# mLSTM decays read from SBUF instead of made by TensorE, and the last output gate's projection moved into the attention steps

### What is the reference?

```python
u = rms_norm(h, attn_pre_norm)
c_q, c_kv, k_rope, m_q, m_k, m_v, m_o, m_i, m_f = split_cols(u @ w_in)
qk = silu(causal_dwconv(concat(m_q, m_k), conv_w, conv_b))       # 4 heads of 128
# mLSTM, stabilised, per head: f = log_sigmoid(m_f + bias), b = cumsum(f)
d  = where(tril, b[:, None] - b[None, :] + (m_i + bias)[None, :], -inf)
s  = (q @ k.T) * exp(d - m_j)
hm = (s @ v) / max(|s.sum(-1)|, exp(-m_j))
mlstm_out = sigmoid(m_o) * rms_norm(hm, mlstm_norm)
mla_out   = causal_mla(...)                                       # softmax attention
h = h + rms_norm(concat(mla_out, mlstm_out) @ w_out, attn_post_norm)
```

### What does the change do?

The decays are no longer made by TensorE. GpSimd stores the four rows r to DRAM, loads each back to all 128 partitions (four transfers of 256 KB), and adds the causal mask to every block of 128 columns in a second tile. ScalarE's exponential reads these tiles: the columns before the diagonal block from the plain copy, the diagonal block from the masked one, so two instructions for a unit in place of one, apart from each head's first unit. A unit then needs one score bank; the units go round banks 2, 0 and 1, and bank 6 is left free. `mo3` is no longer one of the dense projections: it is made in four quarters of six matmuls as fills of the steps 2, 4, 8 and 9, into bank 6, and its slab comes after that of `exp0`. Slab conversions of the attention move from steps 3 and 9 to steps 8 and 12, the fills v2 and v3 move one step ahead, the tanh of the last gate from step 10 to 12. The selectors that VectorE set and the split of r are gone.

```diff
-DENSE = [f"m{c}{h}" for h in range(ML_H) for c in "qko"]
+DENSE = [f"m{c}{h}" for h in range(ML_H) for c in "qko"][:-1]
...
-EXPANSIONS = {0: "qpe0", 1: "qpe1", 3: "v0", 5: "v1", 7: "v2", 8: "v3", 10: "kn0", 11: "qn0", 13: "kn1", 14: "qn1",
+EXPANSIONS = {0: "qpe0", 1: "qpe1", 3: "v0", 5: "v1", 6: "v2", 7: "v3", 10: "kn0", 11: "qn0", 13: "kn1", 14: "qn1",
...
-GATE_TANH = {4: 2, 10: 3}
+LAST_GATE_AT = (2, 4, 8, 9)
+GATE_TANH = {4: 2, 12: 3}
 FILLS = {"first": ({step: (key, 0, KD) for step, key in EXPANSIONS.items()}
+                   | {step: ("mo3", 2 * n, 2 * n + 2) for n, step in enumerate(LAST_GATE_AT)}
...
-FIRST_CONVERT = {3: "exp0", 9: "exp1", 22: "exp2"}
+FIRST_CONVERT = {8: "mo3", 12: "exp1", 22: "exp2"}
...
-SCORE_BANKS = {"ml": (0, 1, 2, 6), "mla": (0, 1, 2), "df": (0, 1, 2, 6), "fx": (0, 1)}
+SCORE_BANKS = {"ml": (2, 0, 1), "mla": (0, 1, 2), "df": (0, 1, 2, 6), "fx": (0, 1)}
...
+            pool.wait_ge(sem.r_done, 1)
+            pool.dma_start(decay_rows, tiles[0:ML_H, PROB]).then_inc(sem.decay_stored, 16)
+            pool.wait_ge(sem.decay_stored, 16)
...
+            for h in range(ML_H):
+                pool.dma_start(decays(h), decay_rows[h].partition_broadcast(P)).then_inc(decay_loaded[h], 16)
+            pool.wait_ge(sem.square_loaded, 16)
+            for h in range(ML_H):
+                pool.wait_ge(decay_loaded[h], 16)
+                if h == ML_H - 1:
+                    pool.wait_ge(sem.operand_lo, SPLIT_NO[CONV[6]] + 1)
+                nc.gpsimd.tensor_tensor(early[:, DECAYS_MASKED[h]].rearrange("p (i k) -> p i k", k=P), decays(h).rearrange("p (i k) -> p i k", k=P),
+                                        square[:, 1:2].to_broadcast([P, ST, P]), ALU.add).then_inc(sem.decay_masked, 1)
...
             def ml_score(n, h, i):
                 w = (i + 1) * P
                 o = claim(("score", "ml", n, 0))
...
-                pe.matmul(o[:, 0:w], arena[:, SEL, h * P:(h + 1) * P], arena[:, ROWS, 0:w], start=True, stop=False)
-                pe.matmul(o[:, i * P:w], ident_r, mask_r, start=False, stop=True).then_inc(sem.score_ready, 1)
-                o = claim(("score", "ml", n, 1))[:, ml_products(i)]
-                three(o, pair(QH + h, QL + h, cols_=slice(i * P, w)), pair(KH + h, KL + h, cols_=slice(0, w)),
+                    pe.wait_ge(sem.operand_lo, SPLIT_NO[CONV[2 * h + 1]] + 1)
+                three(o[:, 0:w], pair(QH + h, QL + h, cols_=slice(i * P, w)), pair(KH + h, KL + h, cols_=slice(0, w)),
                       True, True).then_inc(sem.score_ready, 1)
...
             def ml_exp(n, h, i, j):
                 w = (i + 1) * P
-                o = full(act, ("score", "ml", n, 1 if i < ST // 2 else 0))
+                if i == 0:
+                    act.wait_ge(sem.decay_masked, h + 1)
                 if n >= 2:
                     act.wait_ge(sem.gated, n - 1)
-                nc.scalar.activation(tiles[:, PROB + exp_slot("ml", n, 0), 0:w], o[:, 0:w], ACT.Exp,
-                                     bias=neg_m[:, i * ML_H + h:i * ML_H + h + 1]).then_inc(sem.exp_done, 1)
+                bias, e = neg_m[:, i * ML_H + h:i * ML_H + h + 1], PROB + exp_slot("ml", n, 0)
+                if i:
+                    nc.scalar.activation(tiles[:, e, 0:w - P], decays(h)[:, 0:w - P], ACT.Exp, bias=bias)
+                nc.scalar.activation(tiles[:, e, w - P:w], early[:, DECAYS_MASKED[h], w - P:w], ACT.Exp, bias=bias).then_inc(sem.exp_done, 1)
...
-                    if name == "mo3":
-                        near_bias()
                     out_gate(i // 3)
...
+            near_bias()
             dve.wait_ge(sem.gate_cols_done, 1)
...
             def first_taken(key):
-                if key[:3] == "qpe":
+                if key == "mo3":
+                    out_gate(ML_H - 1)
+                elif key[:3] == "qpe":
                     qpe_taken(key)
```

More of the change, by code:

```diff
@@ L65 @@
 CONV = [f"m{c}{h}" for h in range(ML_H) for c in "qk"]
-DENSE = [f"m{c}{h}" for h in range(ML_H) for c in "qko"]
+DENSE = [f"m{c}{h}" for h in range(ML_H) for c in "qko"][:-1]
 PHASES = [("mv", 4), ("rg", 1), ("cq0", 1), ("cq1", 1), ("ckv", 1)] + [(key, 1) for key in DENSE] + [
-          ("exp0", 1), ("exp1", 1), ("exp2", 1), ("out1", KD), ("glu_rest", 2 * KF1 - 4), ("down1", 3 * KD), ("proj", 2), ("ple", KD),
+          ("exp0", 1), ("mo3", 1), ("exp1", 1), ("exp2", 1), ("out1", KD), ("glu_rest", 2 * KF1 - 4), ("down1", 3 * KD), ("proj", 2), ("ple", KD),
           ("dq0", 1), ("dk0", 1), ("dv", 4), ("dq1", 1), ("dk1", 1), ("dq2", 1), ("dk2", 1), ("dq3", 1), ("dk3", 1),
@@ L101 @@
                   ("gate_bias", 2), ("b_f_2", 1), ("lam", 4), ("eps", 1), ("eps_down", 1), ("one", 1),
-                  ("inv_freq", 1), ("sign", 1), ("half_pi", 1), ("zero", 1), ("pick", 8), ("pick_ml", 4)]:
+                  ("inv_freq", 1), ("sign", 1), ("half_pi", 1), ("zero", 1), ("pick", 8)]:
     COLS[_name] = NCOLS
@@ L136 @@
 U0 = [0, KD, 3 * KD, 4 * KD, 5 * KD]
-SPLITS = ([f"mv{t}" for t in range(ST)] + ["kpe0", "kpe1", "r"] + CONV[0:2] + ["cq0", "cq1", "ckv"] + CONV[2:]
+SPLITS = ([f"mv{t}" for t in range(ST)] + ["kpe0", "kpe1"] + CONV[0:2] + ["cq0", "cq1", "ckv"] + CONV[2:]
           + ["qpe0"] + [f"v{t}" for t in range(ST)] + ["kn0", "qn0", "kn1", "qn1", "qpe1", "kn2", "kn3", "qn2", "qn3"] + ["p0", "p1"]
@@ L149 @@
 HEADS = {"ml": ML_H, "mla": MLA_H, "df": DF_H, "fx": FX_H}
-PER_UNIT = {"ml": (2, 1), "mla": (1, 1), "df": (2, 2), "fx": (1, 1)}
+PER_UNIT = {"ml": (1, 1), "mla": (1, 1), "df": (2, 2), "fx": (1, 1)}
 def units_of(g):
@@ L239 @@
 MIX_HI, MIX_LO, SET = 0, 8, 16
-QH, QL, KH, KL, VH, VL, ROWS, SEL, BIAS = (SET + n for n in (0, 4, 8, 12, 16, 20, 24, 26, 12))
+QH, QL, KH, KL, VH, VL, BIAS = (SET + n for n in (0, 4, 8, 12, 16, 20, 12))
 A_QPE, A_KPE_H, A_KPE_L = (SET + 25, SET + 29, SET + 8, SET + 12), SET + 27, SET + 28
@@ L244 @@
 ML_KEPT, ML_SQ = (4, 5, 6, 7), (12, 13, 14, 11)
+DECAYS, DECAYS_MASKED = (6, 14, SET + 24, SET + 26), (4, 13, 5, 3)
 POS, TURNS = 15, 7
@@ L280 @@
 PROB, MO, TMP, SSUM, SQ, RSTD, NTILES = 0, 4, 8, 10, 11, 13, 14
-SECOND_FILL_BANK, SECOND_FILLS = 6, ("qpe3", "kn3", "qn3", "mlnorm0", "mlnorm2", "fk2", "fk3", "oa1", "oa3", "oa5", "oa7")
+SECOND_FILL_BANK, SECOND_FILLS = 6, ("mo3", "qpe3", "kn3", "qn3", "mlnorm0", "mlnorm2", "fk2", "fk3", "oa1", "oa3", "oa5", "oa7")
 PT_BANKS, STAT_BANK = {"ml": (3, 4), "mla": (3, 4), "df": (3, 4), "fx": (2, 3, 4)}, 7
-SCORE_BANKS = {"ml": (0, 1, 2, 6), "mla": (0, 1, 2), "df": (0, 1, 2, 6), "fx": (0, 1)}
[L284 to L287, removed]
+SCORE_BANKS = {"ml": (2, 0, 1), "mla": (0, 1, 2), "df": (0, 1, 2, 6), "fx": (0, 1)}
 CTX_BANKS = {"ml": (5,), "mla": (5,), "df": (5,), "fx": (5,)}
@@ L306, in at_head @@
     return h if step >= lag and (step - lag) % ST == 0 and 0 <= h < HEADS[a] else None
-def ml_products(i):
-    first = S // 2 if i < ST // 2 else 0
-    return slice(first, first + (i + 1) * P)
 def first_turn(it):
@@ L344, in fill @@
             use(key, own, filled, (sem.part_kept, m + 1))
+        elif key == "mo3":
+            use(key, own, slab(key), (sem.gate_in, ML_H))
         elif key == "gates2":
@@ L368, in attention @@
                 n = SCORE0[a] + per * u + j
[L369 to L380, removed]
+                free = (sem.gated, u + 1) if a == "ml" else (sem.exp_done, EXP0[a] + PER_UNIT[a][1] * u + j + 1)
+                use(("score", a, u, j), SCORE_BANKS[a][(per * u + j) % len(SCORE_BANKS[a])], (sem.score_ready, n + 1), free)
             n = UNIT0[a] + u
@@ L595, in __init__ @@
         self.ctx_read = new("ctx_read")
-        self.sel_set = new("sel_set")
+        self.decay_stored = new("decay_stored")
+        self.decay_masked = new("decay_masked")
         self.bias_near = new("bias_near")
@@ L602, in build @@
     scratch = nc.dram_tensor("bias_rows", [DF_H, S], F32, kind="Internal").ap()
+    decay_rows = nc.dram_tensor("decay_rows", [ML_H, S], F32, kind="Internal").ap()
     with ExitStack() as ctx:
@@ L655, in build @@
         fox_rows_set = [ctx.enter_context(nc.semaphore(f"fox_rows_set{h}")) for h in range(FX_H)]
+        decay_loaded = [ctx.enter_context(nc.semaphore(f"decay_loaded{h}")) for h in range(ML_H)]
         x_loaded = [ctx.enter_context(nc.semaphore(f"x_loaded{k}")) for k in range(KD)]
@@ L711, in aside_whole, with decays @@
             return aside_raw[:, first:first + 2].rearrange("p t n -> p (t n)")
+        def decays(h):
+            n = DECAYS[h]
+            return early[:, n] if n < SET else arena[:, n].bitcast(F32)
         def conv_tile(n):
@@ L859, in _ @@
             pool.dma_start(early[:, POS].bitcast(I32), pos_in.partition_broadcast(P)).then_inc(sem.pos_loaded, 16)
+            pool.wait_ge(sem.r_done, 1)
+            pool.dma_start(decay_rows, tiles[0:ML_H, PROB]).then_inc(sem.decay_stored, 16)
+            pool.wait_ge(sem.decay_stored, 16)
+            pool.wait_ge(sem.operand_lo, SPLIT_NO["ckv"] + 1)
+            pool.wait_ge(sem.stat_ready, NORM_NO["ckv"] + 1)
```

(40 more changed lines are left out.)

### What does the profiler show before the change?

How to read it: one execution, slowest core, us unless ns; L and a number is a source line. 1 busy time by engine, 2 the same in 40 slices (tenths; PEclk the granted TensorE clock), 3 DMA queues, 4 the chain that set the end, 5 groups by cost and what they waited for, 6 DMA issues and landing times.

```text
span 1295.0 us, 17500 instructions
## 1 busy us (share of the span) xinstructions
PE 1274.3 (98%) x6418; PEld 1076.7 (83%) x6418; DVE 768.6 (59%) x1248; ACT 548.9 (42%) x909; POOL 33.2 (3%) x40
## 2 busy tenths in 40 slices
PE   9999899999999999999999999999999999999997
PEld 7887797998888888888888888888998888888886
DVE  7876687466444444322784896798867522455334
ACT  5655665444222223222563654677543222222221
POOL 4000000000000000000000000000000000000002
PEclk9999999999999999999999999999999999999998
DMA  5232112112333333333234332423112322332332
GB/s 197 82 98 82 34 33 105 59 51 97 97 97 97 97 97 114 106 105 102 93 98 121 94 95 83 118 77 115 50 53 95 98 97 97 98 95 94 104 97 82
DMA packets 37067, 119.91 MB, mean 93 GB/s; under 512 B 4492, under 2 KB 6668, under 8 KB 37008
## 3 DMA queue, kind: packets, MB, share of 16 engines
q1 hardware_dynamic: 35744, 116.93, 28.5%
q0 software_dynamic: 544, 1.58, 0.4%
q10 hardware_dynamic: 720, 0.60, 0.1%
HBM read 111.74 MB, written 2.11 MB: 88 GB/s over the span
## 4 chain that ended last, share of the span: by engine, by line
PE 92%; DVE 5%; ACT 1%; issue 1%; DMA 0%; ACTq 0%; DVEq 0%
PE bank L905 28%; PE bank L906 28%; PE bank L907 28%; PE bank L1006 2%; PE bank L1099 1%; DVE tiles L2153 1%; PE bank L1431 1%; DVE arena L2156 1%; DVE w_lo L2153 1%; DVE probsT L2153 1%; DVE tiles L2156 1%; PE bank L1128 0%; PE bank L1144 0%; DMA aside_raw<-in_stream 0%; PE bank L1391 0%
## 5 line engine op out<-in xcount | busy, mean ns | idle before, releaser
L2153 DVE TENSOR_TENSOR w_lo<-raw_slab,w_hi 128x1024 fp32r<-128x1024 f32 x198 | 242.3, 1224 | 269.6 <-ACT w_hi L1549 268.7
L905 PE MATMUL bank<-u_hi,w_hi 128*128 128x512 f32 x824 | 322.8, 392 | 0.0
L907 PE MATMUL bank<-u_hi,w_lo 128*128 128x512 f32 x824 | 321.0, 390 | 0.0
L906 PE MATMUL bank<-u_lo,w_hi 128*128 128x512 f32 x824 | 320.9, 389 | 0.0
L1549 ACT ACTIVATE w_hi<-raw_slab 128x1024 fp32r<-128x1024 f32 x198 | 208.8, 1055 | 184.5 <-PE bank L907 180.3
L905 PE MATMUL bank<-arena,w_hi 128*128 128x512 f32 (+1 forms) x692 | 261.0, 377 | 1.6 <-DVE tiles L2153 0.6
L906 PE MATMUL bank<-arena,w_hi 128*128 128x512 f32 (+1 forms) x692 | 259.3, 375 | 0.0
L907 PE MATMUL bank<-arena,w_lo 128*128 128x512 f32 (+1 forms) x692 | 259.2, 375 | 0.0
L907 PEld LDWEIGHTS bank<-u_hi,w_lo 128*128 128x128 f32 x824 | 154.6, 188 | 32.6
L905 PEld LDWEIGHTS bank<-u_hi,w_hi 128*128 128x128 f32 x824 | 154.8, 188 | 31.6 <-issue 0.9
L906 PEld LDWEIGHTS bank<-u_lo,w_hi 128*128 128x128 f32 x824 | 154.8, 188 | 30.4
(11 more groups left out here) (273 smaller groups left out, 1469.2 us busy)
## 6 DMA issues: line engine op xcount, KB each, us to landing
raw_slab<-in_stream SPq DMA_DIRECT2D x198, 512.0 KB, 3.4
aside_raw<-in_stream SPq DMA_DIRECT2D x8, 512.0 KB, 5.7
arena<-arena SPq DMA_DIRECT2D x32, 128.0 KB, 2.3
residual<-in_xT SPq DMA_DIRECT2D x8, 256.0 KB, 6.5
out_hT<-residual SPq DMA_DIRECT2D x12, 128.0 KB, 1.7
arena<-forget_rows SPq DMA_DIRECT2D x8, 128.0 KB, 2.3
tiles<-in_pT POOLq DMA_DIRECT2D x2, 256.0 KB, 3.0
tiles<-bias_rows POOLq DMA_DIRECT2D x1, 512.0 KB, 4.5
```

Of the source, the lines that this page charges most:

```text
L905: pe.matmul(o, ws[0], xs[0], start=first, stop=False)
L906: pe.matmul(o, ws[0], xs[1], start=False, stop=False)
L907: return pe.matmul(o, ws[1], xs[0], start=False, stop=last)
L2153: return nc.vector.tensor_tensor(o, a, b, op)
```

### How fast was the old version?

| | before |
|---|---|
| median of 3 runs | 1297.55 us (1297.18 to 1297.94) |
| span of the profiled execution | 1295.0 us |
| TensorE busy | 1274.3 us (98%) |
| VectorE busy | 768.6 us (59%) |
| ScalarE busy | 548.9 us (42%) |
| GpSimd busy | 33.2 us (3%) |
| TensorE busy from 120 to 150 us | 26.07 of 30.00 us |
| TensorE busy from 150 to 180 us | 29.09 of 30.00 us |
| TensorE busy from 180 to 210 us | 28.30 of 30.00 us |
| granted TensorE clock in these three stretches | 1.00, 1.00, 1.00 |

### Did it help?

The kernel needs nearly the same time, 0.24% more.

The changed kernel takes 1300.05 us (median of 16 runs, 1299.38 to 1302.08) against 1297.25 us before: 2.8 us longer, a ratio of 1.0024 with a 95% interval of 1.0018 to 1.0031.

The account below looks back on a forecast made before the run. TensorE was taken to bound the kernel where the change acts, but with gaps. 0.6 us sooner, 5.4 added, 3 hidden and 3.3 for decays gave 1.5 us less, about 1296; predicted 1296.4 us, range 1293.2 to 1300.0.

Parts of the forecast that it names:

- a sum of 1.5 us less: Whole kernel: 0.6 us sooner, 5.4 added, 3 hidden and 3.3 for the decays make 1.5 us less, about 1296 us.
- The new wait: Ahead of the second rotary fill: without the gate, TensorE runs empty for some 5.5 us behind VectorE's last-key chain.
- strongest way to slower: Clock halves in the new gap; 18 matmuls take 0.45 not 0.23 us, 4 us lost, 1300.2 us; three chances in ten.
- The second rotary fill starts 0.6 us sooner: Behind the last key: VectorE saves the gate's own pass, so this fill starts about 0.6 us sooner.
- 3 us hidden in gaps: Steps 2, 4, 8 and 9: the gate's quarters fill about 3 us of the transposes' 4.8 us of waits.
- 3.3 us for the decays: Behind the first two units: dropped decay matmuls save 3.3 of 3.8 us; 0.5 us falls into the new gap.

### Why was the prediction wrong?

It forecast 1296.4 us, no change within 0.2%, from a sum of 1.5 us less; the kernel takes 1300.05 us in place of 1297.25, 0.24% longer and just outside the range of 1293.2 to 1300.0. Three terms of the sum failed: 3 us of the gate's work were to be hidden in waits, and 0.85 were; the halved clock was kept out of the sum, and it cost 1.9; the second rotary fill was to start 0.6 us sooner, and it started 0.11 later. Together they are 4.8 us, against 4.6 between the sum (1.5 less) and the trace (3.08 more).

**The main cause.** The last output gate's 24 matmuls, 5.4 us, were what TensorE did while VectorE worked through the last key of the mLSTM. Moved into the attention steps, they leave a wait of 6.37 us ahead of the second rotary fill (the second piece of the rotary queries' matmuls, which waits until VectorE has read the first), during which the granted clock falls to half; TensorE works at 1.2 GHz for 4.4 us more, which costs 1.9 us. The gate's quarters come back in steps whose waits shrink by only 0.85 us in all. Putting the gate back in its place, together with the slab conversions and fills that had moved with it and with everything of the decays kept, brings the kernel to 1296.94 us against 1297.00 before: the 2.8 us are the gate's move.

**The new wait: right.** The prediction said that VectorE's chain hangs on the last key and not on the gate, so that TensorE would run empty for some 5.5 us. It was 6.37 us. The wait by itself costs nothing against the kernel before, since the second rotary fill starts at nearly the same time; what costs is the gate's work behind it and the clock.

**The clock: the right mechanism, given too small a chance and too large a price.** The prediction had the halved clock as its strongest way to slower, with three chances in ten and 4 us on 18 matmuls. The trace shows the granted clock at 0.50 from shortly after 124 us to about 130.9 us, with the six matmuls of the second rotary fill 0.43 us apart and full rate again after about the first two of the gate's first quarter. Filling the wait with 24 matmuls of no use kept the clock at 1.00 and cut 1.93 us from the stretch behind (70.64 us in place of 72.57); the time was 1298.44 us, 1.4 us above the kernel before in place of 2.8. That the 1300.2 us of this rival lie so close to the measured 1300.05 is luck: it priced the clock 2.1 us too high, and the two other terms that failed were 2.9 us too low together. And its range ended just below this case, to which it gave three chances in ten. The Trainium skill ("TensorE: Matmul & The Clock Gate", "Part 1: The HAM clock gate") says that an idle TensorE is throttled to 1.2 GHz and has to be busy again for the full rate; this trace agrees in both directions, with 0.50 from the middle of the wait and 1.00 again after TensorE was back at work. The new wait is four times the longest that this stretch had before (1.50 us, behind which the clock held), and the trace of the kernel before has a row for the fall too: behind its last matmul, at 1287.47 us, the granted clock was 0.50 from 1289 us to the end. So the fall belonged in the sum itself.

**"The second rotary fill starts 0.6 us sooner": wrong, it starts 0.11 us later.** VectorE's last split took 1.12 us in place of 0.69 us, because GpSimd was adding the last head's mask from 123.48 to 124.74 us. With the gate in its old place and that mask made some 29 us earlier, the split took 0.69 us in place of 1.14 and TensorE's wait behind it fell from 1.55 to 1.09 us (one run). The Trainium skill ("SBUF — State Buffer", "SBUF: two separate sides") says that a VectorE operation with two SBUF inputs and a GpSimd operation that reads SBUF exclude each other; the split reads two SBUF tiles and the addition reads SBUF, and the trace agrees in kind: the split took 0.43 us longer where the two overlapped by 0.57 us. The prediction did not see that the last mask waits for a tile of the convolution, which is why it falls into this chain. The saved pass of the gate was there as forecast, about 0.6 us; the hold-up of 0.43 us and an offset of 0.27 us, by which the last key's projection came later already, took it back.

**"3 us hidden in gaps": wrong, 0.85 us.** The waits behind the second rotary fill came to 4.11 us before and to 3.26 us after. The waits move with the work of VectorE and ScalarE, so that other work of TensorE does not simply fill them. The 1.50 us at step 5 shrank to 0.41, but the wait at step 14 is 1.45 us, behind the slab conversion that the change moved to step 12 (VectorE from 155.29 to 156.52 us), and two of 0.70 us wait for VectorE's split of the fill one step before. Which of the moved pieces makes which wait was not tried one by one.

**"3.3 us for the decays": right for TensorE's work, too much as a gain of time.** With the decays alone changed the kernel took 1296.94 us, no gain at all (ratio 0.9998, 0.9989 to 1.0007). TensorE's wait ahead of step 5 grew from 1.50 to 2.80 us, and behind it the clock was halved for 3.4 us. Filling that wait with 11 matmuls of no use, 2.5 us of work, kept the clock at 1.00 and made the kernel 1295.82 us against 1297.38 (0.9987, 0.9978 to 0.9996): adding work to TensorE was faster. The traces say where the gain had gone. From the second rotary fill to the short wait in the MLA units that all these kernels have, the stretch was 69.60 us before, 67.40 with the decays alone and the clock kept, and 68.87 with the decays alone: the decays are worth 2.20 us there, of which the clock took 1.47, and the later start of the fill, by 0.75 us, took the rest. With the gate moved as well, its quarters stand in step 5's wait (0.41 us is left of it) and the clock holds there.

**The sum, mended.** Behind the second rotary fill: 5.4 us of the gate, less 3.4 for the decays of 14 units at 0.24 us (an estimate from the third unit), less 0.85 of waits, and 1.9 of halved clock, make 3.05 us; the trace has 72.57 us after and 69.60 before, 2.97 us more. With the 0.11 us of the later start that is the loss at the end of the stretch, 3.08 us.

**What stays open.** Putting three quarters of the gate's matmuls into the wait won back 1.8 us by the medians and left the time at 1298.01 us, with runs from 1296.31 to 1299.37; the profiled run took 1296.32, and no trace shows what the longer ones met. The gate's move with the decays left on TensorE was not tried.

### What carries over to other kernels?

Before work is moved away from a place, look at what it covers there: 5.4 us of matmuls that looked like a load were the cover of another engine's chain, and the place they left cost a wait and then a halved clock. In a stretch where TensorE waits for another engine, saving its own work can gain nothing: taking 3.4 us away only lengthened a wait and halved the clock behind it, and 2.2 us of it showed in the trace only when 2.5 us of matmuls of no use were put into that wait (1.6 us by the medians). So price every wait that a change opens twice, once as idle time and once by the granted clock behind it, and read the clock by the window, not only the busy share.

### What did the runs show of the hardware that was not expected?

With the decays alone changed, a wait of TensorE of 2.80 us was followed by a halved clock, and the fall came only at about 135.4 us, 1.2 us after TensorE had gone back to work at 134.23. With the last mask made earlier as well, behind a wait of 2.78 us, it came at about 133.7 us, just as TensorE went back to work at 133.63. A wait of 1.50 us in the kernel before, and one of 2.39 us in the profiled run with three quarters of the gate put into the new wait, were followed by none. A GpSimd addition over 128x512 held up a VectorE split of the same size by 0.43 to 0.45 us, two thirds of its own 0.69 us. At half clock a matmul of 512 columns started 0.43 us after the one before it, at full clock 0.23 us.
